# Scores of latent attention in row tiles: two heads side by side, and rotary parts in four groups of 32 rows

### Which function is being tuned?

```python
def mla_attend(q_nope, q_pe, k_nope, k_pe, v, q_pos, k_pos):
    s = (jnp.einsum('bqhd,bkhd->bhqk', q_nope, k_nope).astype(jnp.float32)
         + jnp.einsum('bqhr,bkr->bhqk', q_pe, k_pe).astype(jnp.float32)) * MLA_SCALE
    visible = (k_pos[None, :] // CHUNK) <= (q_pos[:, None] // CHUNK)
    s = jnp.where(visible[None, None], s, -jnp.inf)
    p = jax.nn.softmax(s, axis=-1).astype(v.dtype)
    return jnp.einsum('bhqk,bkhd->bqhd', p, v)
```

### What does the change do?

The weights are reordered when they are loaded, so that one projection gives the unrotated parts of both heads (64 rows each) and another the rotary parts of both heads, each with the swapped copy. VectorE multiplies the rotary chunks by cosine and sine; four transfers on the sync queue bring the other 32 rows of each head across, and one addition of 1152 columns finishes the rotation, twice over in both 32-row halves of a head. The scores of both heads are made together: unrotated parts in two row tiles of 64 rows, then rotary parts in four row tiles of 32 rows, one for each head and each half (512 columns) of its scores. The key is kept once, with four copies of its rotary part. The order of two chunks of `mix` and the places of some buffers change with it.

```diff
-CHUNKS = [("q", 0, 0), ("k", 0), ("q", 0, 1), ("k", 1), ("q", 0, 2), ("v", 0), ("q", 1, 0), ("v", 1), ("q", 1, 1),
-          ("q", 1, 2), ("a",)]
+ROTARY, NOPES = 0, 1
+CHUNKS = [("q", ROTARY, 0), ("k", 0), ("q", ROTARY, 1), ("k", 1), ("q", ROTARY, 2), ("v", 0), ("q", NOPES, 0), ("v", 1),
+          ("q", NOPES, 1), ("q", NOPES, 2), ("a",)]
+LAST_ROTARY, TURN_AT = CHUNKS.index(("q", ROTARY, 2)), CHUNKS.index(("q", NOPES, 1))
...
-            sp.dma_start(rope_pe[:], io["rope_pe"]).then_inc(rope_in, 16)
+            for at in (0, 64):
+                sp.dma_start(rope_pe[at:at + 64], io["rope_pe"][64:P]).then_inc(rope_in, 16)
+
+            def pair_weights(i):
+                src = io["w_pass"][i]
+                for part in (ROTARY, NOPES):
+                    for kb in range(2):
+                        at = 256 * part + P * kb
+                        by_head = src[:, 0:512].rearrange("p (h k n) -> p h k n", h=2, k=4)
+                        sp.dma_start(w_pass[:, i % 2, at:at + P].rearrange("p (h n) -> p h n", h=2),
+                                     by_head[:, :, 2 * kb + 1 - part]).then_inc(w_pass_in[i % 2], 16)
+                sp.dma_start(w_pass[:, i % 2, 512:896], src[:, 512:896]).then_inc(w_pass_in[i % 2], 16)
+                sp.dma_start(w_pass[0:64, i % 2, 896:1024], src[64:P, 896:1024]).then_inc(w_pass_in[i % 2], 16)
+                sp.dma_start(w_pass[64:P, i % 2, 896:1024], src[0:64, 896:1024]).then_inc(w_pass_in[i % 2], 16)
+
             for i in range(2):
-                sp.dma_start(w_pass[:, i], io["w_pass"][i]).then_inc(w_pass_in[i % 2], 16)
+                pair_weights(i)
...
+            def swap_queries(i):
+                sp.wait_ge(q_evac, evacuated(i, LAST_ROTARY, "dve"))
+                if i:
+                    sp.wait_ge(q_rotated, i)
+                for at in (0, 32, 64, 96):
+                    other = at + 32 if at % 64 == 0 else at - 32
+                    sp.dma_start(q_turned[at:at + 32], q_rope[i % 2][other:other + 32]).then_inc(q_swapped, 16)
...
-                    act.activation(k_pass[s][0:64, 0, 512 * k:512 * k + 512], bank[7][0:64], ACT.Copy)
-                    act.activation(k_pass[s][0:64, 1, 512 * k:512 * k + 512], bank[7][64:P], ACT.Copy).then_inc(kv_evac, 1)
+                    act.activation(k_nope[s][:, 512 * k:512 * k + 512], bank[7], ACT.Copy).then_inc(kv_evac, 1)
...
-                dve.scalar_tensor_tensor(q_pass[i % 2][:, hh, frames(c)], bank[7][:, 0:CH], MLA_SCALE,
-                                         rope_pe[:, frames(c)], ALU.mult, ALU.mult).then_inc(q_evac, 1)
+                if part == ROTARY:
+                    dve.scalar_tensor_tensor(q_rope[i % 2][:, frames(c)], bank[7][:, 0:CH], MLA_SCALE, rope_pe[:, frames(c)],
+                                             ALU.mult, ALU.mult).then_inc(q_evac, 1)
+                else:
+                    dve.tensor_scalar(q_nope[i % 2][:, frames(c)], bank[7][:, 0:CH], MLA_SCALE, None,
+                                      ALU.mult).then_inc(q_evac, 1)
+                if n == TURN_AT:
+                    dve.wait_ge(q_swapped, 64 * (i + 1))
+                    dve.wait_ge(q_evac, evacuated(i, LAST_ROTARY, "dve"))
+                    dve.tensor_tensor(q_rope[i % 2][:], q_rope[i % 2][:], q_turned[:], ALU.add).then_inc(q_rotated, 1)
...
-            def scores(t, hh):
-                kind, i, _ = STEPS[t]
-                if PREVIOUS[t][hh] is not None:
-                    pe.wait_ge(exp_done, PREVIOUS[t][hh] + 1)
+            def scores(t):
+
+
+                _, i, _ = STEPS[t]
+                s = i % 2
+                for hh in range(2):
+                    if PREVIOUS[t][hh] is not None:
+                        pe.wait_ge(exp_done, PREVIOUS[t][hh] + 1)
                 if t == FIRST[i]:
                     pe.wait_ge(q_evac, evacuated(i, NCK - 1, "dve"))
+                    pe.wait_ge(q_rotated, i + 1)
                     pe.wait_ge(kv_evac, evacuated(i, LAST_KEYS, "act"))
-                    pe.wait_ge(kpe_spread, 176)
+                    pe.wait_ge(kpe_spread, 80)
+                parts = [[], []]
                 for j, first, width in spans(t):
                     for at, end in pieces(first, width):
-                        mm = pe.matmul(S[hh][:, at:end], q_pass[i % 2][:, hh, tile(j)],
-                                       k_pass[i % 2][:, hh, at - first:end - first], start=True, stop=True)
-                mm.then_inc(s_ready, 1)
+                        parts[at // 512].append((j, at, end, slice(at - first, end - first)))
+                for part in parts:
+                    for n, (j, at, end, keys) in enumerate(part):
+                        for hh in range(2):
+                            rows = slice(64 * hh, 64 * hh + 64)
+                            pe.matmul(S[hh][:, at:end], q_nope[s][rows, tile(j)], k_nope[s][rows, keys], start=n == 0,
+                                      stop=False, skip_group_check=True)
+                for n in range(max(len(part) for part in parts)):
+                    for hh in range(2):
+                        for half, part in enumerate(parts):
+                            if n < len(part):
+                                j, at, end, keys = part[n]
+                                rows = slice(64 * hh + 32 * half, 64 * hh + 32 * half + 32)
+                                mm = pe.matmul(S[hh][:, at:end], q_rope[s][rows, tile(j)], k_rope[rows, keys], start=False,
+                                               stop=True, skip_group_check=True)
+                        if n == max(len(part) for part in parts) - 1:
+                            mm.then_inc(s_ready, 1)
...
                     if t < N_STEPS and hh < n_heads(t):
-                        sample_scores(t) if STEPS[t][0] == "sbs" else scores(t, hh)
+                        if STEPS[t][0] == "sbs":
+                            sample_scores(t)
+                        elif hh == 0:
+                            scores(t)
```

More of the change, by code:

```diff
@@ L147 @@
 SPLIT_AFTER = {3: 0, 5: 1, 7: 2, 8: 3}
-MIX_HI = (0, 1, 2, 3, 5, 8, 6, 7)
-MIX_LO = (10, 11, 12, 13, 4, 9, 14, 15)
+MIX_HI = (0, 1, 2, 3, 8, 5, 6, 7)
+MIX_LO = (10, 11, 12, 13, 9, 4, 14, 15)
 N_MEM = NTILE + DB // 2
@@ L286 @@
 COPIES = [{e: COPIER[:n].count(e) for e in ("act", "dve")} for n in range(len(COPIER) + 1)]
-CHUNKS = [("q", 0, 0), ("k", 0), ("q", 0, 1), ("k", 1), ("q", 0, 2), ("v", 0), ("q", 1, 0), ("v", 1), ("q", 1, 1),
-          ("q", 1, 2), ("a",)]
+ROTARY, NOPES = 0, 1
+CHUNKS = [("q", ROTARY, 0), ("k", 0), ("q", ROTARY, 1), ("k", 1), ("q", ROTARY, 2), ("v", 0), ("q", NOPES, 0), ("v", 1),
+          ("q", NOPES, 1), ("q", NOPES, 2), ("a",)]
 NCK = len(CHUNKS)
+LAST_ROTARY, TURN_AT = CHUNKS.index(("q", ROTARY, 2)), CHUNKS.index(("q", NOPES, 1))
 SPLIT_FROM = 2
-LAST_QUERIES = CHUNKS.index(("q", 1, 2))
+LAST_QUERIES = CHUNKS.index(("q", NOPES, 2))
 WQ_STEPS, CQ_STEP = {13: 2, 21: 3}, 15
@@ L451, in build @@
         r = Region(off_b, 10 * ROW)
-        q_pass, k_pass, v_pass, at_pair = [], [], [], []
+        q_nope, q_rope, k_nope, v_pass, at_pair = [], [], [], [], []
         for i in range(2):
             at_pair.append(r.at)
-            q_pass.append(r(f"q_pass{i}", [P, 2, T]))
-            k_pass.append(r(f"k_pass{i}", [P, 2, TP]))
+            q_nope.append(r(f"q_nope{i}", [P, T]))
+            q_rope.append(r(f"q_rope{i}", [P, T]))
+            k_nope.append(r(f"k_nope{i}", [P, TP]))
             v_pass.append(r(f"v_pass{i}", [P, NTILE, P]))
+        k_rope = r("k_rope", [P, TP])
+        at_turned = r.at
+        q_turned = r("q_turned", [P, T])
         r = Region(off_w, 24576)
@@ L473, in build @@
         cq_lo = Region(off_b + Z_CQ * ROW, 2 * ROW)("cq_lo", [P, 2, T], F32R)
-        rope_tmp = q_pass[1][64:96, 0]
+        rope_tmp = q_rope[1][64:96]
         hide = Region(at_bd, 512)("hide", [P, P])
-        kbuf0 = Region(at_pair[0] + 17408, 4096)("kbuf0", [P, 2, 512])
-        prob0 = Region(at_pair[1] + 4608, 4096)("prob0", [P, 2, 512])
+        kbuf0 = Region(off_b + 17408, 4096)("kbuf0", [P, 2, 512])
+        prob0 = Region(off_b + 26112, 4096)("prob0", [P, 2, 512])
         sb_rows = Region(at_kbuf, 4096)("sb_rows", [P, DB, 2, 64])
@@ L485, in build @@
         cache_v = z[:, Z_SQ:Z_SQ + 2, 0:TP].rearrange("p b (k d) -> p b k d", k=4)
-        r = Region(at_pair[0], 21504)
+        r = Region(at_pair[0], at_pair[1] - at_pair[0])
         lat_k = [r(f"lat_k{b}", [P, PAST])[:] for b in range(DB)]
+        r = Region(at_turned, ROW)
         lat_v = [r(f"lat_v{b}", [P, PAST])[:] for b in range(2)]
@@ L588, in build @@
         proj_done, q_evac, kv_evac = sem("proj_done"), sem("q_evac"), sem("kv_evac")
+        q_swapped, q_rotated = sem("q_swapped"), sem("q_rotated")
         s_ready, row_max, sb_masked, exp_done, p_ready = (
@@ L666, in halves, with latent_rows @@
             return [(block_of_z, slice(0, 64)), (block_of_z, slice(64, P))]
+        def latent_rows(b):
```

(44 more changed lines are left out.)

### What does the profiler show before the change?

One profiled execution on the slowest core, in us unless ns is written; L12 is line 12 of the kernel. 1 busy time (PEld: TensorE's weight loads), 2 busy tenths in 40 slices (PEclk: granted clock), 3 DMA queues, 4 the chain that ended last, 5 costly groups with the idle time before them and its releaser, 6 DMA issues.

```text
span 1707.1 us, 26494 instructions
## 1 busy us (share of the span) xinstructions
PE 1676.4 (98%) x10483; PEld 1546.3 (91%) x10483; DVE 1063.6 (62%) x1434; ACT 531.1 (31%) x961; POOL 500.1 (29%) x231
## 2 busy tenths in 40 slices
PE   9999999999999999999999999999999999999998
PEld 8899889666667699998999999999999999999997
DVE  7483476796666655437577656565655656565566
ACT  6220121686566442115332130211203021121222
POOL 2683132000000114330234333333433333343342
PEclk9999999999999999999999999999999999999999
DMA  5322111420122314316211111111111111111113
GB/s 206 92 85 81 54 39 37 136 65 34 74 88 69 112 55 148 119 37 265 90 38 38 50 37 49 37 47 39 37 49 37 49 37 40 46 37 49 38 47 112
DMA packets 36333, 119.41 MB, mean 70 GB/s; under 512 B 6048, under 2 KB 9344, under 8 KB 33952
## 3 DMA queue, kind: packets, MB, share of 16 engines
q1 hardware_dynamic: 33952, 108.89, 19.7%
q10 hardware_dynamic: 2304, 9.44, 1.6%
HBM read 100.86 MB, written 15.17 MB: 68 GB/s over the span
## 4 chain that ended last, share of the span: by engine, by line
PE 92%; DVE 3%; ACT 2%; issue 1%; POOL 1%; DMA 0%; SPq 0%; DVEq 0%; ACTq 0%; POOLq 0%
PE scores L2085 35%; PE bank L2085 34%; PE scores L2390 3%; PE bank L2447 3%; PE scores L2181 2%; PE bank L2471 2%; PE scores L2412 1%; PE bank L2094 1%; PE scores L2103 1%; PE bank L2501 1%; PE bank L2505 1%; PE bank L2464 1%; PE bank L2741 1%; DVE kbuf L1731 1%; ACT m_prob L1343 0%
## 5 line engine op out<-in xcount | busy, mean ns | idle before, releaser
L907 POOL TENSOR_TENSOR w_hi<-w_raw,zero 128x1024 fp32r<-128x1024 f32 x96 | 187.5, 1953 | 1115.0 <-PE bank L2085 471.4
L2085 PE MATMUL scores<-act_hi,w_hi 128*128 128x384 f32 x936 | 315.6, 337 | 0.9 <-POOL w_lo L910 0.9
L2085 PE MATMUL scores<-act_lo,w_hi 128*128 128x384 f32 x936 | 314.5, 336 | 0.0
L2085 PE MATMUL scores<-act_hi,w_lo 128*128 128x384 f32 x936 | 314.5, 336 | 0.0
L910 POOL TENSOR_TENSOR w_lo<-w_raw,w_hi 128x1024 fp32r<-128x1024 f32 x96 | 252.6, 2631 | 7.5
L2013 DVE TENSOR_TENSOR x<-bank,x 128x384 f32<-128x384 f32 x216 | 120.5, 558 | 103.5 <-PE bank L2085 103.5
L2085 PE MATMUL bank<-act_hi,w_hi 128*128 128x384 f32 x528 | 178.3, 338 | 0.9 <-POOL w_lo L910 0.9
L2085 PEld LDWEIGHTS scores<-act_hi,w_hi 128*128 128x128 f32 x936 | 176.0, 188 | 2.5 <-POOL w_lo L910 1.5
L2085 PE MATMUL bank<-act_hi,w_lo 128*128 128x384 f32 x528 | 177.4, 336 | 0.0
L2085 PE MATMUL bank<-act_lo,w_hi 128*128 128x384 f32 x528 | 177.4, 336 | 0.0
L2085 PEld LDWEIGHTS scores<-act_lo,w_hi 128*128 128x128 f32 x936 | 176.0, 188 | 0.0
(11 more groups left out here) (398 smaller groups left out, 3109.5 us busy)
## 6 DMA issues: line engine op xcount, KB each, us to landing
w_raw<-wstream SPq DMA_DIRECT2D x106, 512.0 KB, 3.6
x_blk<-xT ACTq DMA_DIRECT2D x8, 576.0 KB, 4.7
x_mid<-x_blk ACTq DMA_DIRECT2D x8, 576.0 KB, 3.1
x<-x_mid SPq DMA_DIRECT2D x4, 1152.0 KB, 5.2
z<-cache_k SPq DMA_DIRECT2D x4, 1024.0 KB, 5.3
z<-cache_v SPq DMA_DIRECT2D x4, 1024.0 KB, 7.4
mk_c<-mk_c SPq DMA_DIRECT2D x4, 1024.0 KB, 11.7
mv_c<-mv_c SPq DMA_DIRECT2D x4, 1024.0 KB, 13.7
```

The source lines that it names most:

```text
L907: pool.tensor_tensor(w_hi[:, k], w_raw[:, k], zero[:].unsqueeze(2).to_broadcast([P, KB, P]), ALU.add).then_inc(w_rounded, 1)
L2085: mm = pe.matmul(out, w[:, k, at + kb], x(kb), start=first and kb == 0 and n == 0, stop=last and kb == n_kb - 1 and n == 2)
```

### How fast was the old version?

| what | value |
|---|---|
| median of 3 runs | 1708.63 us (1708.52 to 1708.9) |
| the profiled execution's own time | 1708.89 us |
| its span in the trace | 1707.1 us |
| TensorE matmul busy | 1676.4 us (98% of the span) |
| VectorE, ScalarE, GpSimd busy | 1063.6, 531.1, 500.1 us |
| first and last MLA score product (L2390) start | 378.9 and 570.8 us |
| 378.9 to 572.0 us: TensorE, VectorE, ScalarE busy | 188.33, 130.73, 123.15 us |
| granted TensorE clock there | 1.00 |

### What happened to the run time?

The edit cost 0.92% of the run time.

The changed kernel takes 1723.56 us (median of 5 runs, 1720.32 to 1728.11), against 1708.56 us for the kernel before beside it: a ratio of 1.0092, with a 95% interval of 1.0079 to 1.0105. It is slower by about 15 us, outside the forecast range.

What follows compares the result with a forecast made beforehand. TensorE was taken to bound the attention stage. A 6 us saving in the first three pairs, 4.5 us lost in the last and 2 us for transfers summed to about 0: 1709 us, range 1699 to 1719 us.

Steps and rivals of the forecast that it cites:

- The saving of the tiles per step: Scores of a full step of two heads: 3.0 us instead of 3.6 us, saving 0.6 to 0.9 us in each of 16.
- The rival that four row groups would not overlap: Rotary scores: no overlap beyond two groups, 1.8 us instead of 1.0, about 1721 us; chance of any slower end 0.32.
- The last pair: Last head pair: 5.6 us behind the scores, steps of 8.6 us against 7.3 us, four steps lose 4 to 5 us.
- in the first three pairs the projections fill the gap and save about 2 us a pair, 6 us: First three head pairs: projections occupy TensorE during the wait behind the joint scores, saving about 2 us a pair, 6 us.
- The rotation's addition: First three pairs: the extra addition may delay the second head's maximum and lessen the 6 us saving; no size given.
- The transfers: Fourteen weight transfers instead of two go ahead of the stores that the first evacuation awaits: 1 to 3 us lost.

### Why was the prediction wrong?

The main cause of the 15 us is the new order of TensorE's work, not the tiles. Both heads' scores come in one block that waits for both exponentials of the step before, and what VectorE and ScalarE do for the two heads then has to pass one after the other while TensorE has too little else to do. With that order and wait alone, on the old products and the old layout, the kernel took 1719.9 us against 1706.9 us. With both heads also announced only at the end of the block it took 1723.9 us, as much as the changed kernel with its 1723.6 us. In the traces, the MLA stretch, that is the time of the four pairs of heads, was 196.3 us before, 208.0 and 210.7 us in these two, and 206.9 us in the changed kernel: the tiles took back part of what the order cost.

**The saving of the tiles per step was nearly right.** I expected 3.0 us for the scores of a full step of two heads instead of 3.6 us, and called that 0.6 to 0.9 us; only the 0.6 follows. The changed kernel has 3.0 to 3.2 us: 1.92 to 2.00 us for the unrotated parts in two row groups, 1.07 to 1.18 us for the rotary parts in four. That saves 0.5 to 0.65 us. The short step of each pair, with 512 columns for each head, has nothing to gain: its rotary parts fill two row groups only, and its scores take 1.06 + 1.06 us where they took 1.05 + 0.86 us, 0.2 us more. The rival that four row groups would not overlap was wrong. Its time of 1721 us came out near the measured one for another reason.

**The last pair was right in kind and a little small.** I said that its steps would grow from 7.3 to 8.6 us, as 5.6 us of maxima, copy and exponential would stand behind the scores, and that four steps would lose 4 to 5 us. The gap was 5.3 us. Three of its full steps took 8.4 us and the first 7.4 us; the first two had been shorter before (6.4 us) than the 7.3 us that I took for all. The four together lost 5.3 us, and the short step behind them, which I had left out, 0.9 us more: 6.2 us for the pair.

**The step that failed is "in the first three pairs the projections fill the gap and save about 2 us a pair, 6 us".** They lost 0.9, 1.4 and 2.1 us, 4.4 us together: 10 us of error in the sum, and most of what the forecast missed. I had counted the projections of the next pair of heads, which TensorE makes in chunks between the steps, as free work for the gap. They fill it in part only. All chunks go through one PSUM bank, and a chunk can start only when VectorE or ScalarE has emptied it of the one before, in an order where that stands behind the maxima. The chain of the changed kernel in pair 1 shows it (start us, us, what); L2570 is a projection of keys, L2451 the rotary scores, L1805 the evacuation of a projection by VectorE:

```profile
451.64 1.17 PE scores L2451 x8
453.09 0.38 issue
453.49 0.57 issue
454.06 0.28 DVE neg_max L1755
454.54 0.53 DVE q_rope L1805
455.11 1.12 PE bank L2570 x2
```

TensorE ends the scores, a maximum, a copy and an evacuation go by on VectorE, and then only the projection starts. Over the first three pairs, the waits view has TensorE waiting 8.2 us for such evacuations ahead of projections, against 1.0 us in the kernel before and 5.4 us with the order and wait alone; 3.9 us of it stand before the last chunk of a pair, which also reads what was evacuated. In the order and wait alone, without tiles, the same three pairs lost 1.7, 1.8 and 2.3 us, so this is not a cost of the new layout.

**The rotation's addition** I named but gave no price. It costs 1.35 us of VectorE a pair and lies on the chain in three of the four (at 363, 423 and 535 us). With it left out, the trace was 3.6 us shorter there (0.9 us ahead of the first scores, 2.7 us in the pairs), which the timed runs don't make sure of: their median fell by 2.9 us, or by 1.2 us if each kernel is set against the kernel before beside it.

**The transfers** that go ahead of the stores I had put at 1 to 3 us, and what is seen fits that: the scores start 2.3 us later. Without the addition they started 0.9 us earlier again, so that some 1.4 us may be the transfers. No run isolates them, and the start alone varied by 1.6 us between executions of the same code ahead of it. But VectorE's timeline in the changed kernel shows the wait for the stores, which go out from 317 us instead of 309 us:

```profile
330.13 0.56 DVE L1805 SCALAR_TENSOR_TENSOR q_rope<-bank,rope_pe 128x384 f32<-128x384 f32 x1 [4.90 <-DMA o_skv<-z]
```

**The clock** I had not counted. Behind the pairs, the latent attention has a pause of TensorE, followed by half clock. In the changed kernel's profiled execution the windows view has this (stretch, length, busy time and instructions of TensorE, weight loads, VectorE, ScalarE and GpSimd, then the granted clock, the share of the transfer engines and GB/s):

```profile
596.00:600.00 4.00, 2.29 (x9) 1.34 (x9) 2.38 (x6) 1.54 (x4) 0.09 (x1) 0.90 0.43 135
600.00:604.00 4.00, 4.00 (x17) 2.55 (x16) 1.13 (x3) 0.08 (x1) 0.00 (x0) 0.50 0.00 0
```

A granted clock of 0.50 is 1.2 GHz. Over the whole latent stretch it was 0.91 of 36.2 us, which I estimate at 6.5 us at half clock, against 0.95 of 34.4 us before, 3.4 us at half clock; half of the difference is 1.5 of the 1.8 us. It may be chance of the execution as much as the change: with the addition left out the same stretch had a clock of 1.00 and took 33.1 us, and with the order and wait alone 1.00 and 33.0 us, but with the maxima shortened 0.86 and 37.3 us.

Put together, in traces: the order and wait cost 11.7 us in the MLA stretch, announcing both heads at the end 2.7 us more, and the changed kernel with the addition left out is 6.5 us below that, which is what the tiles still save behind such a chain, less what transfers and layout cost there. The addition takes 2.7 us, the start 2.3 us, the clock 1.8 us. The sum is 11.7 + 2.7 - 6.5 + 2.7 + 2.3 + 1.8 = 14.7 us, the difference of the spans. It must come out so, since each term is a difference of two traces; it shows the sizes and proves no cause. In the last pair the tiles' saving does arrive, since it lies on the loop: 8.4 us a step instead of the 9.0 us of the same order on the old products.

The Trainium skill says in "TensorEngine Tiling (Array Packing)", section "PSUM Bottleneck", that tiling speeds up TensorE but not the evacuation of PSUM, which may then become the bottleneck. The trace agrees in part: 5.3 us of maxima, copy and exponential, which mostly read PSUM, stand between two tiled blocks of scores, and with the maxima shortened the MLA stretch of the changed kernel fell by 5.8 us, against 1.2 us in the kernel before. But the same 5.3 us stand behind the old products once both heads share a block, so here it is the new order that put this work in the way, and not faster products.

### What carries over to other kernels?

Before two products are put side by side in tiles, look at what ran between them. If one head's products covered the other head's maximum, copy and exponential, the pair costs that cover, and the price is the serial time of the other engines from the end of the block to its next start, set against what TensorE really can do meanwhile. Work that needs its bank emptied by those same engines is poor filler: here TensorE waited 8.2 us ahead of it in three pairs. The order can be tried first on the old products: it is a small edit, and here it showed 13 us of loss without any tile.

### What did the runs show of the hardware?

Four row groups of 32 rows run side by side in fp32: 1024 columns of scores for each of two heads, split in halves, took 1.07 to 1.18 us, where two groups of 64 rows took 1.92 to 2.00 us for the same columns. Between the two kinds of tile the chain shows no pause: in one step of the last pair the products of 64 rows end at 565.69 us, and those of 32 rows start there.

The executions of the changed kernel spread more than those of the kernel before: 1720.3 to 1728.1 us against 1705.3 to 1709.1 us. The longest one had a mean granted clock of 0.994, the shortest 0.997. Why they differ was not tested.
